# Two-layer streaming encoder: identity loaded inside the first phase, first dense units handed over between phases, semaphores cleared one phase late

**Profiler page.** How to read it: one execution, slowest core, us unless ns; L and a number is a source line. 1 busy time by engine, 2 the same in 40 slices (tenths; PEclk the granted TensorE clock), 3 DMA queues, 4 the chain that set the end, 5 groups by cost and what they waited for, 6 DMA issues and landing times. The chain is left out here.

```text
span 3049.1 us, 44796 instructions
## 1 busy us (share of the span) xinstructions
PE 2922.5 (96%) x17423; PEld 2662.2 (87%) x17423; DVE 1513.4 (50%) x2569; ACT 996.3 (33%) x1797; POOL 699.0 (23%) x406
## 2 busy tenths in 40 slices
PE   8899899989999999999989999988999999999998
PEld 8889877679899999999879899976989998989897
DVE  4489799842544444444451255546154444443445
ACT  3376578761221212112130244333031121212122
POOL 2221111112112111111121355544221111111211
PEclk9999999999999999999999999998999999999999
DMA  4422612342111111010104333266220101010111
GB/s 143 108 67 71 158 43 42 63 149 73 63 41 42 42 41 55 28 55 28 55 3 146 101 96 117 75 215 217 75 70 28 55 28 55 28 55 28 55 41 62
DMA packets 196023, 222.38 MB, mean 73 GB/s; under 512 B 27745, under 2 KB 172065, under 8 KB 195890
## 3 DMA queue, kind: packets, MB, share of 16 engines
q1 hardware_dynamic: 155490, 156.61, 16.7%
q10 hardware_dynamic: 40400, 63.97, 6.4%
HBM read 170.58 MB, written 49.95 MB: 72 GB/s over the span
## 5 line engine op out<-in xcount | busy, mean ns | idle before, releaser
L791 DVE TENSOR_TENSOR h<-mlp_dn_acc,h 128x512 f32<-128x512 f32 x576 | 397.4, 691 | 339.6 <-PE mlp_dn_acc L761 339.6
L780 DVE TENSOR_TENSOR mlp_sq<-mlp_relu 128x384 f32<-128x384 f32 x192 | 165.8, 863 | 555.1 <-ACT mlp_relu L684 555.1
L684 ACT ACTIVATE mlp_relu<-mlp_up_acc 128x384 f32<-128x384 f32 x192 | 94.5, 492 | 563.5 <-PE mlp_up_acc L746 563.5
L746 PE MATMUL mlp_up_acc<-end_xT_hi,end_w_hi 128*128 128x384 f32 x768 | 258.0, 336 | 2.3 <-PEq L70 2.3
L746 PE MATMUL mlp_up_acc<-mid_xT_hi,mid_w_hi 128*128 128x384 f32 x768 | 257.7, 336 | 2.5 <-PEq L70 2.5
L746 PE MATMUL mlp_up_acc<-end_xT_hi,end_w_lo 128*128 128x384 f32 x768 | 257.9, 336 | 0.0
L746 PE MATMUL mlp_up_acc<-end_xT_lo,end_w_hi 128*128 128x384 f32 x768 | 257.8, 336 | 0.0
L746 PE MATMUL mlp_up_acc<-mid_xT_hi,mid_w_lo 128*128 128x384 f32 x768 | 257.5, 335 | 0.0
L746 PE MATMUL mlp_up_acc<-mid_xT_lo,mid_w_hi 128*128 128x384 f32 x768 | 257.4, 335 | 0.0
L761 PE MATMUL mlp_dn_acc<-mid_w_hi,mlp_hid_hi 128*128 128x512 f32 x576 | 224.6, 390 | 0.0
L761 PE MATMUL mlp_dn_acc<-mid_w_lo,mlp_hid_hi 128*128 128x512 f32 x576 | 224.5, 390 | 0.0
(11 more groups left out here) (322 smaller groups left out, 7184.5 us busy)
## 6 DMA issues: line engine op xcount, KB each, us to landing
spare_w<-in_ffn_w_up ACTq DMA_DIRECT2D x15, 1024.0 KB, 5.4
mid_w_raw<-in_ffn_w_down ACTq DMA_DIRECT2D x15, 1024.0 KB, 4.8
end_w_raw<-in_ffn_w_up ACTq DMA_DIRECT2D x15, 1024.0 KB, 5.3
end_w_raw<-in_ffn_w_down ACTq DMA_DIRECT2D x15, 1024.0 KB, 4.8
proj_w_raw<-in_a_w_in SPq DMA_DIRECT2D x8, 1024.0 KB, 6.0
mid_w_raw<-in_b_w_in SPq DMA_DIRECT2D x6, 1024.0 KB, 6.3
spare_w<-in_b_w_in SPq DMA_DIRECT2D x5, 1024.0 KB, 7.6
qT<-proj0b_stage SPq DMA_DIRECT2D x24, 192.0 KB, 1.8
```

The costliest lines, as they stand in the source:

```text
L684: act.activation(relu[:, u % 2, :], up_acc[:, u % 3, 0:GW], ACT.Relu).then_inc(relu_done, 1)
L746: mm = pe.matmul(up_acc[:, u % 3, 0:GW], w_up_s[a][:, k, j * P:(j + 1) * P], x_s[c][:, k, g * GW:(g + 1) * GW], start=(n == 0), stop=(n == ...
L780: dve.tensor_tensor(sq[:, u % 2, :], relu[:, u % 2, :], relu[:, u % 2, :], ALU.mult)\
L791: dve.tensor_tensor(cols, dn_acc[:, v % 3, :], cols, ALU.add).then_inc(added, 1)
```

**Old kernel.**

| What | Value |
|---|---|
| time, median of 3 | 3053.84 us (3050.44 to 3054.59) |
| the profiled execution's own time | 3050.92 us |
| its span in the profile | 3049.1 us |
| TensorE (PE) busy | 2922.5 us, 96% |
| VectorE, ScalarE, GpSimd busy | 50%, 33%, 23% |
| mean granted clock of TensorE | 0.983 |
| TensorE idle before the last two tiles' transposes of out1 and before the first product of mlp1 | 2.12, 1.23 and 2.28 us |
| TensorE idle until the barrier (queue L70), seven of the seams | state 5.6, mlp 4.8 (2 times), out0 4.3, att 4.1, proj0b 3.5, proj1b 3.1, proj1a 2.3 us |
| TensorE idle before the first transposes of the first block | 10.37 us |
| granted clock in 2234 to 2252 us | 0.66 in 2240 to 2246, 0.50 in 2246 to 2252 |

**Reference program.**

```python
def reference(...):
    for i in range(2):                        # layer 0: sparse attention, layer 1: gated linear attention
        up, us = rmsnorm(hp, norm_mix[i]), rmsnorm(hs, norm_mix[i])
        if i == 0:   # x @ w_in -> q, k, v, indexer q/k, weights; top-k choice; attention; @ w_o
            mp, k1, v1, i1 = dsa_prompt(up, a_w_in, a_w_o)
            ms, k2, v2, i2 = dsa_sample(us, cache_k, cache_v, cache_kidx, a_w_in, a_w_o)
        else:        # x @ w_in -> q, k, v, g, a (a has 16 columns); log-gates from a @ w_a2; chunked scan; @ w_o
            mp, s1 = gla_prompt(up, b_w_in, b_w_a2, b_b_a, b_norm, b_w_o)
            ms, s2 = gla_sample(us, state_gla, b_w_in, b_w_a2, b_b_a, b_norm, b_w_o)
        hp, hs = hp + mp, hs + ms
        hp = hp + square(relu(rmsnorm(hp, norm_ffn[i]) @ w_up[i])) @ w_down[i]
        hs = hs + square(relu(rmsnorm(hs, norm_ffn[i]) @ w_up[i])) @ w_down[i]
    return rmsnorm(hp, norm_final), rmsnorm(hs, norm_final), k1, v1, i1, s1, k2, v2, i2, s2
```

**Patch.** The identity is loaded in the first block, behind the first tile's load, and TensorE waits for it. In that block the first tile is split and multiplied before the second tile is transposed. The first two units of a next block (`pe_next_unit`, `next_unit`) are computed at the end of the block ahead (proj0a, out0, mlp0, out1), one before and one after the last two tiles' transposes where there is a norm, into PSUM banks that both blocks share; the next block starts with its third. A block's semaphores are cleared at the start of the block that comes after it, without a barrier of their own. The last stores of proj0b and att are waited for one block later. The 16-column chunk of proj1a takes its weights unsplit in fp32, in two products by `xT_hi` and `xT_lo`, its three groups of rows going to three 32-column groups of TensorE.

```diff
 class Block:
+    ended = []
+    def program(self):
+        if Block.ended:
+            self.nc.clear_and_free_semaphores(Block.ended)
+        Block.ended = self.sems
+        return self.nc.Block()
     def __exit__(self, *a):
-        if a[0] is None:
-            self.nc.clear_and_free_semaphores(self.sems)
-            self.nc.all_engine_barrier()
         return self.ctx.__exit__(*a)
...
 class Gemm:
+    def pe_narrow(self, pe, us):
...
+        for k in range(KB):
+            for x in (self.sh.xhi, self.sh.xlo):
+                for u in us:
+                    mm = pe.matmul(self.acc[u["p0"]:u["p0"] + u["m"], u["i"] % NA, 0:GW], self.sh.raw[:, s, k, 0:u["m"]],
+                                   x[:, k, u["g"] * GW:(u["g"] + 1) * GW].bitcast(F32), start=(n == 0), stop=(n == last))
...
+    def pe_next_unit(self, pe, form, x):
+        i = len(self.units) + x
+        if x == 0:
+            pe.wait_ge(self.wlo_done, self.splits(len(self.chunks)))
+        pe.wait_ge(self.unit_out, i - self.NA + 1)
...
+        for k in range(KB):
+            for a, c in TERMS:
...
+                mm = pe.matmul(self.acc[:, i % self.NA, 0:GW if form == "T" else CW], lhs, rhs, start=(n == 0), stop=(n == last))
+                n += 1
+        mm.then_inc(self.next_done, 1)
...
 def gemm_phase(...):
             def _(sp):
                     st.load(sp, 0)
+                    if ident_table is not None:
+                        sp.dma_start(sh.ident[:, :], ident_table).then_inc(ident_in, 16)
...
             def _(act):
                         st.act_sumsq(act, t)
-                        if t == 0 and not preset:
+                        if t == 0 and st.normed:
+                            gm.act_first_hi(act, (0,))
+                            st.act_hi(act, 0)
+                            gm.act_first_hi(act, (1,))
+                        elif t == 0 and not preset:
                             gm.act_first_hi(act)
...
             def _(pe):
                 if st:
+                    if ident_table is not None:
+                        pe.wait_ge(ident_in, 16)
                     st.pe_transpose(pe, 0)
                     for t in range(NT):
-                        if t + 1 < NT:
-                            st.pe_transpose(pe, t + 1)
+                        for x in range(NT):
+                            if t == max(x - 1, int(st.normed and x == 1)) and x > 0:
+                                st.pe_transpose(pe, x)
                         st.wait_ready(pe, t + 1)
                         gm.pe_unit(pe, head_units[t])
...
                 if tail:
+                    tail.wait_ready(pe, GRP)
+                    gm.pe_next_unit(pe, follow, 0)
                     tail.pe_transpose(pe, NT - 2)
                     tail.pe_transpose(pe, NT - 1)
+                    gm.pe_next_unit(pe, follow, 1)
+                elif follow:
+                    gm.pe_next_unit(pe, follow, 0)
+                    gm.pe_next_unit(pe, follow, 1)
...
             def _(dve):
+                if follow:
+                    dve.wait_ge(gm.next_done, 2)
...
 def mlp_phase(...):
+                def next_unit(j):
+                    tail.wait_ready(pe, GRP)
+                    n = 0
+                    for k in range(KB):
+                        for a, c in TERMS:
+                            mm = pe.matmul(up_acc[:, j, 0:GW], w_up_s[a][:, k, j * P:(j + 1) * P], x_s[c][:, k, 0:GW],
+                                           start=(n == 0), stop=(n == len(TERMS) * KB - 1))
+                            n += 1
+                    mm.then_inc(next_done, 1)
                 chunks_loop(pe, body)
                 if y is None:
+                    pe.wait_ge(up_lo_done, NCH)
+                    pe.wait_ge(relu_done, NCH * UU)
+                    next_unit(0)
                     tail.pe_transpose(pe, NT - 2)
                     tail.pe_transpose(pe, NT - 1)
+                    next_unit(1)
...
 def encoder(...):
-        ident_in = ctx.enter_context(nc.semaphore("ident_in"))
-        with nc.Block() as block:
-            @block.sync
-            def _(sp):
-                sp.dma_start(ident[:, :], ident_table).then_inc(ident_in, 16)
-                sp.wait_ge(ident_in, 16)
```

More of the change, by code:

```diff
@@ L182, in load @@
                 e.wait_ge(self.t_done, 2 * (t - self.XS + 1))
+        if t == NT - 1 and self.last_stored is not None:
+            e.wait_ge(*self.last_stored)
         e.dma_start(self.x[:, t % self.XS, :], self.src_dram(self.order[t])).then_inc(self.tile_in[t % self.XS], 16)
@@ L281, in __init__ @@
         NB, self.NA = self.NB, acc_ring
-        self.acc = b.ps("acc", [P, self.NA, 512])
-        if any(c["out"] for c in chunks):
-            self.stage = b.sb("stage", [P, NB, GW])
+        self.pre = pre
+        if banks is None:
+            self.acc = b.ps("acc", [P, self.NA, 512])
+        else:
+            self.acc = TwoSlots(*(z if z is not None else b.ps(f"acc{i}", [P, 512]) for i, z in enumerate(banks)))
+        if any(c["out"] for c in chunks):
+            own = b.sb("stage", [P, NB - (last_slot is not None), GW])
+            slots = [own[:, i, :] for i in range(own.shape[1])]
+            if last_slot:
+                slots.insert(last_slot[2], last_slot[0][:, 0:GW])
+            self.stage = TwoSlots(*slots)
         self.w_in = [b.sem("w_in0"), b.sem("w_in1")]
@@ L290, in __init__ @@
             self.w0hi_done, self.w0lo_done = b.sem("w0hi_done"), b.sem("w0lo_done")
-        self.unit_done, self.unit_out = b.sem("unit_done"), b.sem("unit_out")
+        self.unit_done, self.unit_out, self.next_done = b.sem("unit_done"), b.sem("unit_out"), b.sem("next_done")
         if any(c["op"] == "silu" for c in chunks):
             self.sig, self.sig_done = b.sb("sigmoid", [P, NB, CW]), b.sem("sig_done")
-        self.stored = [b.sem(f"stored{i}") for i in range(NB)]
+        self.late = last_slot[2] if last_slot else None
+        self.stored = [last_slot[1] if i == self.late else b.sem(f"stored{i}") for i in range(NB)]
         self.res_in = [b.sem(f"res_in{i}") for i in range(NB)]
@@ L307, in __init__ @@
                 u["i"], u["op"], u["form"] = len(units), c["op"], c["form"]
+                u["narrow"] = c["form"] == "T" and M <= 32
+                u["p0"] = 32 * u["g"] if u["narrow"] else 0
                 u["stores"] = c["out"](u) if c["out"] else []
@@ L343, in sp_first_w, with act_first_hi @@
             sp.dma_start(self.sh.raw[self.first_part(r)], w[:, KB // 2 * r:KB // 2 * (r + 1), :]).then_inc(self.w0_in[r], 16)
-    def act_first_hi(self, act):
-        for r in range(2):
+    def act_first_hi(self, act, parts=(0, 1)):
+        for r in parts:
             if not self.loaded:
@@ L349, in act_first_hi, with dve_first_lo @@
             act.activation(self.sh.whi[self.first_part(r)], self.sh.raw[self.first_part(r)], ACT.Copy).then_inc(self.w0hi_done, 1)
-    def dve_first_lo(self, dve):
-        for r in range(2):
+    def dve_first_lo(self, dve, parts=(0, 1)):
+        for r in parts:
             dve.wait_ge(self.w0hi_done, r + 1)
@@ L413, in sp_end @@
         for s in range(self.NB):
-            if self.n_stores[s]:
+            if self.n_stores[s] and s != self.late:
                 sp.wait_ge(self.stored[s], self.n_stores[s])
@@ L436, in pe_unit @@
         mm.then_inc(self.unit_done, 1)
+    def pe_narrow(self, pe, us):
+        i0, NA = us[0]["i"], self.NA
+        pe.wait_ge(self.wlo_done, self.splits(us[0]["c"]))
+        if us[-1]["i"] >= NA:
+            pe.wait_ge(self.unit_out, us[-1]["i"] - NA + 1)
+        assert us[0]["c"] == len(self.chunks) - 1
+        s, last, n = self.slot(us[0]["c"]), KB * 2 - 1, 0
+        for k in range(KB):
[3 more added lines that the diff above has]
+                                   x[:, k, u["g"] * GW:(u["g"] + 1) * GW].bitcast(F32), start=(n == 0), stop=(n == last))
+                    if n == last:
+                        mm.then_inc(self.unit_done, 1)
+                n += 1
[4 more added lines that the diff above has]
+        pe.wait_ge(self.unit_out, i - self.NA + 1)
+        s, last, n = self.slot(len(self.chunks)), KB * len(TERMS) - 1, 0
+        w, xT = (self.sh.whi, self.sh.wlo), (self.sh.xhi, self.sh.xlo)
+        for k in range(KB):
+            for a, c in TERMS:
+                if form == "T":
+                    lhs, rhs = w[a][:, s, k, x * P:(x + 1) * P], xT[c][:, k, 0:GW]
+                else:
+                    lhs, rhs = xT[c][:, k, x * P:(x + 1) * P], w[a][:, s, k, :]
+                mm = pe.matmul(self.acc[:, i % self.NA, 0:GW if form == "T" else CW], lhs, rhs, start=(n == 0), stop=(n == last))
+                n += 1
+        mm.then_inc(self.next_done, 1)
     def wait_unit(self, e, u):
         i, NB = u["i"], self.NB
-        e.wait_ge(self.unit_done, i + 1)
+        if i >= self.pre:
+            e.wait_ge(self.unit_done, i + 1 - self.pre)
         if i >= NB:
@@ L461, in dve_evacuate @@
```

(69 more changed lines are left out.)

60 lines of the change are left out of this document (35 added, 25 removed).

**Predicted.** It took TensorE, busy 96% of the span, as the bound. Gains of 20 (norm seams), 5 (proj0a to proj0b), 3.7 (start), 5 (other seams, stores) and 0.5 (chunk) made 34 us, kept as 32: 3022 us, range 3008 to 3038.

**After the run.** The kernel needs nearly the same time, 0.43% less.

The changed kernel takes 3040.15 us (median of 6, 3037.16 to 3040.87), the kernel before 3053.48 us on the same chip. The ratio is 0.9957 with a 95% interval of 0.9947 to 0.9968: 13.3 us gained, where 32 had been forecast, and 2 us above the range.

What follows compares the result with a forecast made beforehand.

Steps and rivals of the forecast that it cites:

- the 5.6 us: Seam out1 to mlp1: TensorE's idle times of 2.12, 1.23 and 2.28 us, mostly to be hidden by two moved units.
- the 3.0 us: First up pass of mlp1: 27.98 us against 24.98 later, half-speed matmuls behind the gap; to be won if the clock stays up.
- 6.5 us a seam, 20 us for three: Seams behind out0, mlp0 and out1: gain from two handed-over units, after taking off 2 us of waits that stay.
- Seam proj0a to proj0b 5 us: Seam without a norm tail: 3.5 us of idle and the slow restart removed, about 5 us gained.
- start 3.7 us: Kernel start: 2.2 us from not waiting for the identity, perhaps 1.5 from the first unit going ahead of the second tile.
- The other five seams 0.7 us each: Remaining five seams: each loses one semaphore clear and one barrier, about 0.7 us each; 5 us together with the stores.
- 2 us for the last stores waited for later: Last stores handed over to a later block: about 2 us in all, part of the 5 us term.
- The 16-column chunk, 0 to 1 us: Chunk of proj1a: 12.5 us before, 12 us if three column groups overlap; gain 0 to 1 us.
- The worst case that was priced, three column groups in line: 16-column chunk: groups run one after another, 35 us, +22 us; slower overall had chance 0.04.

**Why the prediction was wrong.**

The forecast was 3022 us, by a gain of 32 us; the gain was 13.3 us. The direction was right, the size not.

**The main cause.** The changed kernel gained little at the two seams into the mlp blocks because ScalarE, not TensorE, sets the pace there. With two units handed over, TensorE needs the first relu one unit, 4.2 us, behind the start of the block. ScalarE has the split of the down weights first in its program; their transfer starts with the block and takes 6.53 us, the split 1.9. TensorE stood 3.86 us in mlp0 and 4.45 us in mlp1, and restarted at the granted clocks 0.74 and 0.61 over the next 6 us. With the relu of the first three units put ahead of that split, and nothing else, the kernel took 3025.43 us instead of 3040.15, both waits were gone and the clock stayed at 1.00. With these two handovers left out the kernel took 3037.85 us: as made, they were worth nothing. In the changed kernel's trace the relu of a unit that TensorE had finished before the block even started ran at 2245.99 us, only when the split ahead of it (from 2244.17, 1.91 us) was ending. The Trainium skill, PSUM — Partial Sum Buffer (Engine vs sequencer instructions), says that the queues of ScalarE, VectorE and GpSimd are strictly first in, first out; this trace agrees.

**The step that failed: two units of the next block put into each of the three seams behind a norm "hide most of the 5.6 us and, if the clock stays up, give back the 3.0 us", 6.5 us a seam, 20 us for three.** It looked at TensorE alone. It held at mlp0 to proj1a, where the next block starts from weights that are already split: leaving that handover out cost 6.3 us, 7.4 in the stretch itself. It failed in the other two, which gave 1.5 and 0.7 us. With ScalarE out of the way the size comes out: the kernel with the relu first took 12.4 us less than the one without these two handovers (3025.43 and 3037.85 us), 6.2 a seam. (No run has the new order without the handovers; in the trace without them TensorE waits for no relu.) The trace of the kernel before had the warning, in mlp1:

```profile
2246.13 0.38 SPq L662 DMA_DIRECT2D end_w_raw<-in_ffn_w_down  x1
...
2251.50 1.92 ACT L678 ACTIVATE end_w_hi<-end_w_raw 128x2048 fp32r<-128x2048 f32 x1 [6.97 <-DMA end_w_raw<-in_ffn_w_down]
2253.38 0.49 ACT L684 ACTIVATE mlp_relu<-mlp_up_acc 128x384 f32<-128x384 f32 x1
```

The down weights were asked for at 2246.13 us and the first relu ran at 2253.38 us, 7.25 us later, as the split ended. There are three banks, so before the change TensorE had three units to do before it needed that relu (12.5 us at full clock); after it, one.

**Seam proj0a to proj0b 5 us, start 3.7 us.** TensorE won a good part of this. Its first transposes ran 1.83 us earlier, its last product for proj0a itself 3.1 us earlier (97.41 us against 100.55), the pause at the seam fell from 3.52 to 0.95 us, and the granted clock in 104.4 to 110.4 us was 1.00 instead of 0.72; its last product of proj0b came 5.8 us earlier. But what follows could not start sooner, and 650 us from the start the lead was 0.95 us. The end of proj0b is set by a search on ScalarE and VectorE that starts with the scores: in the changed kernel VectorE's last step of it starts at 328.09 us and att at 328.57, while TensorE had been idle for 8.30 us (4.12 before). And the scores started at 123.08 us against 122.72 before. The two handed-over units hold TensorE until 103.5 us and so the barrier, and the units ahead of the scores are now six, these two and four more, instead of four; ScalarE waited 7.06 us for a store to free the stage slot of the fifth of them. With four units in place of six the scores started at 116.26 us, the wait fell to 2.36 us and the kernel took 3033.03 us. With both repairs at once it took 3024.98 us, which is 0.4 us less than with the first alone and inside the spread, so the worth of this one is not settled.

**The other five seams 0.7 us each, and 2 us for the last stores waited for later.** Three waits shrank about so: at proj1b to state from 5.57 to 4.85 us, ahead of out1 from 4.6 to 4.0, and at att to out0, with the stores, from 4.27 to 1.43. But the one ahead of att grew, as said, the one at proj1a to proj1b grew from 3.14 to 3.78 us, and the stretches did not get shorter: from the first work of att to that of out0 it is 325.1 us against 324.4 before, and from the start of proj1b to the first transposes behind out1 the lead went from 12.23 to 11.80 us. So the 5 us can't be found in the lead. Whether att's own spread hides a part of it is open.

**The 16-column chunk, 0 to 1 us.** The mechanism was right and the gain larger: 16 x 0.645 = 10.3 us instead of 12.5, so 2.2 us. The worst case that was priced, three column groups in line, did not come: six instructions of 384 columns were issued every 0.645 us, 0.108 us each, where one of 256 columns on the full width took 0.242. The Trainium skill, TensorEngine Tiling (Array Packing) (Key Properties), says that different tiles can run matmuls in parallel; the trace agrees.

**What to carry to other kernels.**

When work is moved across a seam for the engine that bounds the kernel, ask what every other engine has first in its program behind that seam, and when the bounding engine will need it now: the time from the block's start to the first result of the other engine (7.25 us in the kernel before) has to fit under what is left for the bounding engine (4.2 us). Put what frees a buffer ahead of what waits for a transfer. And where a block ends on another engine's chain, look at when that chain starts: at proj0a to proj0b the pause fell from 3.52 to 0.95 us, and the scores still started 0.36 us later.

**What the runs showed that was not expected.**

The same seam kept the full clock in one trace and lost it in another. At out1 to mlp1, pauses of 2.12, 1.23 and 2.28 us were followed by 0.50 of the clock for 6 us in the kernel before; pauses of 2.13, 1.23 and 1.74 us by 1.00 in the changed kernel without the handovers into the mlp blocks. The difference in the last pause did not make the clock fall, as it had fallen ahead of it: the eight transposes behind the pause of 1.23 us took 1.94 us in one and 1.17 us in the other. In the changed kernel the clock fell after single waits of 3.86 and 4.45 us, and stayed up over the filled seam into proj1a (1.07 and 0.53 us). The 3.0 us of a slow restart was therefore won without any handover in one trace. Whether a pause costs it can't be read from its length alone in these runs, and what decides it stays open.

How far a single trace can be trusted depends on the stretch. att took 322.2 to 326.4 us in six traces of one program for it, and the first transposes of proj0a started between 8.54 and 9.67 us, so a difference under 4 us there was no evidence by itself. The stretch of mlp0 took 808.7 to 809.2 us and that of mlp1 834.5 to 834.7 us in the three traces that have the handovers and the old order on ScalarE, and 803.7 and 827.7 us in both traces with the new order.
